# Attention tiles of a head pair in the order 7, 0, 6, 1, 5, 2, 4, 3, with the second score chunk ahead of small turns

## The diff under test

The same tile order holds for all pairs: 7, 0, 6, 1, 5, 2, 4, 3. Within a group of four steps the value products go to PSUM places sorted by tile, and the normalising multiply is cut into runs of neighbouring tiles (two for 0, 1, 6, 7 and one for 2, 3, 4, 5). Where a step of two chunks follows a step of one, its second chunk is issued ahead of the smaller step's turn, on TensorE and VectorE; ScalarE's exponentials of such a step are held until the smaller step's turn copies are done (`scalar_order`). The transposes of the reciprocals go behind the second slot of an iteration instead of ahead of it.

```diff
--- before.py
+++ after.py
@@ -235,10 +235,19 @@
 N_STEPS = STEP_PAIRS * TILES
 
 
+TILE_ORDER = (7, 0, 6, 1, 5, 2, 4, 3)
+
+
+def group_places(group):
+
+    tiles = sorted(TILE_ORDER[group % 2 * 4:group % 2 * 4 + 4])
+    return {tile: place for place, tile in enumerate(tiles)}
+
+
 def attention_step(m):
 
     pair, k = divmod(m, TILES)
-    return pair, (k if pair % 2 else TILES - 1 - k)
+    return pair, TILE_ORDER[k]
 
 
 def score_chunks(m):
@@ -249,6 +258,25 @@
 
 CHUNKS = [(m, c) for m in range(N_STEPS) for c in range(len(score_chunks(m)))]
 CHUNKS_PER_PAIR = len(CHUNKS) // STEP_PAIRS
+
+
+def second_early(m):
+
+    return m < N_STEPS and len(score_chunks(m)) > 1 and len(score_chunks(m - 1)) == 1
+
+
+def scalar_order(schedule):
+
+    out, held = [], []
+    for ev in schedule:
+        if ev[0] == "scores" and ev[2] and ev[1] > 1 and second_early(ev[1]):
+            held.append(ev)
+            continue
+        out.append(ev)
+        if ev[0] == "turn":
+            out += held
+            held = []
+    return out
 
 
 def mixer_schedule():
@@ -261,16 +289,18 @@
             attention.append((("values", m - 1), 0.3 * (attention_step(m - 1)[1] + 1) + 0.5))
             if m % 4 == 0:
                 attention.append((("att", m // 4 - 1), 0))
+        if m and second_early(m + 1):
+            attention.append((("scores", m + 1, 1), 0.45))
         attention.append(("slot", 0))
         if m < N_STEPS:
             attention.append((("turn", m), 0.3 * (attention_step(m)[1] + 1) + 0.5))
             if m % 4 == 3:
                 attention.append((("rz", m // 4), 0))
-        if m + 1 < N_STEPS and len(score_chunks(m + 1)) > 1:
+        if m + 1 < N_STEPS and len(score_chunks(m + 1)) > 1 and not (m and second_early(m + 1)):
             attention.append((("scores", m + 1, 1), 0.45))
+        attention.append(("slot", 0))
         if m < N_STEPS and m % 4 == 3:
             attention.append((("zt", m // 4), 0.5))
-        attention.append(("slot", 0))
     pieces = []
     phases = (TILES + 1) * DN_LAG
     for phase in range(phases):
@@ -756,10 +786,17 @@
         def chunks_before(m, c=0):
             return CHUNKS.index((m, c))
 
-        def att_place(group):
-
-            pair, i = attention_step(4 * group)
-            return mixT_at[:, pair, i // 4 * 512:(i // 4 + 1) * 512].rearrange("p (c n) -> p c n", c=4)
+        def att_runs(group):
+
+            pair = attention_step(4 * group)[0]
+            places = group_places(group)
+            runs = []
+            for tile, place in places.items():
+                if runs and runs[-1][0] + runs[-1][2] == tile:
+                    runs[-1][2] += 1
+                else:
+                    runs.append([tile, place, 1])
+            return [(mixT_at[:, pair, tile * P:(tile + n) * P].rearrange("p (c n) -> p c n", c=n), place, n) for tile, place, n in runs]
 
         block = ctx.enter_context(nc.Block())
 
@@ -1153,6 +1190,7 @@
                 elif ev[0] == "values":
                     m = ev[1]
                     pair, i = attention_step(m)
+                    place = group_places(m // 4)[i]
                     if m == 0:
                         pe.wait_ge(act_took, len(STEPS) - 4)
                     elif m % 4 == 0:
@@ -1162,7 +1200,7 @@
                     for b in range(i + 1):
                         for hh in range(2):
                             j = hh * (i + 1) + b
-                            last = mm(ps[HD * hh:HD * hh + HD, PV, i % 4 * P:(i % 4 + 1) * P],
+                            last = mm(ps[HD * hh:HD * hh + HD, PV, place * P:(place + 1) * P],
                                       v_tok[:, b, pair * P + hh * HD:pair * P + (hh + 1) * HD],
                                       probT[:, j * P:(j + 1) * P], start=(b == 0), stop=(b == i))
                     last.then_inc(s_values, 1)
@@ -1750,8 +1788,11 @@
                     g = ev[1]
                     v.wait_ge(s_values, 4 * g + 4)
                     v.wait_ge(*taken(first_turn[("z", g)]))
-                    tt(att_place(g), flipped(ps[:, 3, :].rearrange("p (c n) -> p c n", c=4)),
-                       flipped(rzb.rearrange("p (c n) -> p c n", c=4)), ALU.mult).then_inc(s_att, 1)
+                    for to, place, n in att_runs(g):
+                        cols = slice(place * P, (place + n) * P)
+                        last = tt(to, flipped(ps[:, 3, cols].rearrange("p (c n) -> p c n", c=n)),
+                                  flipped(rzb[:, cols].rearrange("p (c n) -> p c n", c=n)), ALU.mult)
+                    last.then_inc(s_att, 1)
 
 
             v.wait_ge(ffn_in, 32)
@@ -2156,7 +2197,7 @@
                       ACT.Copy).then_inc(d_act, 1)
 
             idx = 0
-            for ev in SCHEDULE:
+            for ev in scalar_order(SCHEDULE):
                 if ev[0] == "v":
                     if FIRST_V + ev[1] - FIRST_CHUNK < TILES:
                         chunk_exp(FIRST_V + ev[1] - FIRST_CHUNK)
@@ -2168,13 +2209,14 @@
                     if c + 1 < len(score_chunks(m)):
                         continue
                     i = attention_step(m)[1]
+                    place = group_places(m // 4)[i]
                     L = (i + 1) * P
                     act.wait_ge(s_max, chunks_before(m, c) + 1)
                     if m % 4 == 0 and m >= 8:
                         act.wait_ge(s_rz, m // 4 - 1)
                     for hh in range(2):
                         f(prob[m % 2][:, hh, 0:L], prob[m % 2][:, hh, 0:L], ACT.Exp, bias=nmx[:, m % 2, hh:hh + 1],
-                          accum_out=Z[:, m // 4 % 2, i % 4 * 2 + hh:i % 4 * 2 + hh + 1]).then_inc(s_exp, 1)
+                          accum_out=Z[:, m // 4 % 2, 2 * place + hh:2 * place + hh + 1]).then_inc(s_exp, 1)
                 elif ev[0] == "dn":
                     dn(ev[1], ev[2])
                 elif ev[0] == "turn":
```

## The program it belongs to

```python
h = rms_norm(x); p = h @ w_in
mixed = concat([gated_deltanet(...),        # 4 heads of 64, chunks of 64
                dilated_attention(...),     # 8 heads of 64, causal
                conformer_conv(...)])
x = x + mixed @ w_out
x = x + hierarchical_moe(rms_norm(x), ...)  # 32 experts

# attention: three dilated windows, mixed by the softmax of their log-sums
for window, dilation in ((128, 1), (512, 4), (2048, 16)):
    scores = q @ k + bias[bucket(distance)] # causal, within the window
    o, lse = softmax(scores) @ v, logsumexp(scores)
o = sum(softmax(lses) * outs)
```

## The kernel as it stood

| what | value |
|---|---|
| median of 3 runs | 1336.79 us (1334.5 to 1340.18) |
| the profiled execution's own time | 1333.85 us |
| its span | 1332.0 us |
| mean granted TensorE clock | 0.983 |
| PE busy (matmul) | 1249.5 us, 94% |
| DVE busy | 507.0 us, 38% |
| ACT busy | 243.8 us, 18% |
| POOL busy | 189.6 us, 14% |
| chain that ended last | PE 66%, DMA 20%, DVE 6%, issue 3% |

### One profiled run, no edit

How to read it: one execution, slowest core, us unless ns; L and a number is a source line. 1 busy time by engine, 2 the same in 40 slices (tenths; PEclk the granted TensorE clock), 3 DMA queues, 4 the chain that set the end, 5 groups by cost and what they waited for, 6 DMA issues and landing times.

```text
span 1332.0 us, 16674 instructions
## 1 busy us (share of the span) xinstructions
PE 1249.5 (94%) x6320; PEld 625.7 (47%) x6320; DVE 507.0 (38%) x1180; ACT 243.8 (18%) x471; POOL 189.6 (14%) x174
## 2 busy tenths in 40 slices
PE   6999999999999889898999989999999999998994
PEld 3444474455446666665555533334333344433441
DVE  4069696333546666673244533212121111111110
ACT  4000033233114433332111110000000000000000
POOL 2000004332100000100000112221212122121211
PEclk9999999999999999899999999999998999999997
DMA  7010101100111101303542288999999999999981
GB/s 279 0 65 0 63 3 62 47 23 6 52 39 38 37 5 39 107 28 117 212 169 93 83 323 325 409 402 404 409 405 418 407 390 402 398 389 418 417 349 30
DMA packets 52478, 261.84 MB, mean 197 GB/s; under 512 B 22771, under 2 KB 23043, under 8 KB 40108
## 3 DMA queue, kind: packets, MB, share of 16 engines
q1 hardware_dynamic: 42684, 243.74, 45.2%
q0 software_dynamic: 9520, 16.82, 5.2%
q10 hardware_dynamic: 192, 0.18, 0.1%
HBM read 245.96 MB, written 29.93 MB: 207 GB/s over the span
## 4 chain that ended last, share of the span: by engine, by line
PE 66%; DMA 20%; DVE 6%; issue 3%; DVEq 2%; ACT 2%; POOL 0%; SPq 0%; POOLq 0%; ACTq 0%
PE ps L1299 19%; PE ps L1002 11%; PE ps L998 10%; PE ps L1193 8%; DMA arena<-in_ex_down 8%; DMA out<-arena 6%; DMA arena<-h_rows,arena 3%; PE ps L1134 2%; DMA arena<-in_ex_gate 2%; PE ps L1165 2%; PE ps L1150 2%; DVE arena L1714 1%; PE ps L1224 1%; PE ps L1286 1%; DVEq L1475 1%
## 5 line engine op out<-in xcount | busy, mean ns | idle before, releaser
L1299 PE MATMUL ps<-arena 128*32 128x512 f32 (+2 forms) x2496 | 494.1, 603 | 16.0 <-DMA arena<-in_ex_up 6.9
L1299 PEld LDWEIGHTS ps<-arena 128*32 128x32 f32 (+2 forms) x2496 | 173.6, 132 | 296.1 <-issue 291.9
L1002 PE MATMUL ps<-arena 128*128 128x512 f32 x384 | 169.7, 594 | 0.0
L998 PE MATMUL ps<-arena 128*128 128x512 f32 x320 | 137.6, 593 | 0.0
L1877 DVE TENSOR_TENSOR arena<-arena,ps 128x512 f32<-128x512 f32 x23 | 15.8, 689 | 276.1 <-PE ps L1299 275.9
L2369 POOL DMA_INDIRECT out<-arena x38 | 60.7, 1597 | 383.6 <-DMA out<-arena 203.8
L1193 PE MATMUL ps<-arena 128*128 128x512 f32 x256 | 113.3, 596 | 0.8 <-DVE arena L1753 0.8
L1002 PEld LDWEIGHTS ps<-arena 128*128 128x128 f32 x384 | 71.1, 190 | 81.2 <-issue 79.6
L998 PEld LDWEIGHTS ps<-arena 128*128 128x128 f32 x320 | 60.8, 190 | 76.6 <-issue 76.6
L1883 DVE TENSOR_SCALAR arena<-ps,arena 128x1024 f32<-128x1024 f32 x23 | 29.5, 1284 | 150.3 <-PE ps L1299 145.8
L1193 PEld LDWEIGHTS ps<-arena 128*128 128x128 f32 x256 | 47.9, 191 | 54.8 <-issue 53.5
(11 more groups left out here) (317 smaller groups left out, 1135.7 us busy)
## 6 DMA issues: line engine op xcount, KB each, us to landing
arena<-in_ex_gate SPq DMA_DIRECT2D x32, 2048.0 KB, 24.0
arena<-in_ex_up SPq DMA_DIRECT2D x32, 2048.0 KB, 21.5
arena<-in_ex_down SPq DMA_DIRECT2D x32, 2048.0 KB, 24.8
arena<-in_w_in SPq DMA_DIRECT2D x5, 2048.0 KB, 7.9
arena<-in_x SPq DMA_DIRECT2D x16, 512.0 KB, 6.2
arena<-bias_by_distance SPq DMA_DIRECT2D x4, 1024.0 KB, 5.5
arena<-in_w_out SPq DMA_DIRECT2D x8, 512.0 KB, 7.4
out<-arena SPq DMA_DIRECT2D x8, 512.0 KB, 2.6
```

Source lines behind the costliest of these rows:

```text
L998: last = mm(ps[:, bank, :], w[:, k, col:col + P], hT[:, k, m * 512:(m + 1) * 512], **f)
L1002: last = mm(ps[:, bank, :], hT[:, k, m * P:(m + 1) * P], w[:, k, 0:512], **f)
L1299: last = mm(ps[r0:r1, to, :], rowsT[:, k, r0:r1], weights[buf][:, k, cols], start=(k == 0), stop=(k == n_k - 1))
```

## Expected

The prediction took TensorE to bound the stretch where the change acts, with only its idle time able to shrink. Its terms, 2 + 5 - 2.5 = 4.5 us saved, took 1336.8 to about 1332 us, range 1320 to 1344.

## On the chip

Slower: a run takes 0.57% more time than it did.

The changed kernel took 1343.08 us (median of 14 runs, 1338.56 to 1348.55), the kernel before beside it 1337.04 us (14 runs). The ratio is 1.0057, 95% interval 1.0042 to 1.0071: slower by 0.57%, where 1332 us was forecast. The profiled execution took 1345.72 us with a span of 1343.9 us.

A forecast was written before the change was run, and what follows sets the result against it.

The forecast's parts named there:

- TensorE bounds the stage, its own work stays, only idle time can change: Where the change acts, TensorE is busy 7.45 to 9.75 of ten us; no work added or dropped, idle time can shrink.
- 5 us from the clusters of small steps: Where small steps stand together, mixing gives each small step's chain a large neighbour to hide behind: 5 us saved.
- About 2 us of new waits: At a large step after a small one, second chunk and exponentials stand behind only small work: about 2 us lost.
- The 0.5 us for extra pieces of the normalising multiply: In the normalising multiply, extra pieces were to cost 0.5 us.
- Perhaps 2 of the 4.9 us: At the turning of the reciprocals, an extra slot ahead takes perhaps 2 us off a 4.9 us wait.
- The way to the other side: 15 large steps after small ones each wait 1 us: 15 us new against 7 saved, 1345 us; no separate chance.

The follow-up runs named there:

- the first four experiments: Changed kernel with: old tile order back, 1336.79 us; no early second chunk, 1342.36; small steps' exponentials late on ScalarE, 1331.65; that on VectorE too, 1342.64.

## Looking back

### Why the prediction missed

**The main cause.** In the mixed order, a small step's exponentials stand in ScalarE's queue ahead of the turn copies of the large step before it (its transposed probabilities, copied out of PSUM), and wait there for their own maximum. TensorE's transposes waited 11.0 us for ScalarE's copies, against 2.0 us before. With those exponentials alone moved behind the copies, on ScalarE only, the kernel took 1331.65 us against 1343.08 us, and that wait was 3.4 us. With the tile order alone put back it took 1336.79 us, a ratio of 1.0008 to the kernel before.

The trace shows the queue's behaviour: at one such step ScalarE sat idle 2.68 us for a maximum, ran the exponentials, and only then the copies of two DeltaNet pieces and the turn copy, for which TensorE had waited 1.84 us; with the exponentials listed later the same copies ran first, and TensorE waited 0.25 us. The Trainium skill, "PSUM — Partial Sum Buffer", section "Engine vs sequencer instructions", says that "ScalarE/VectorE/GpSimdE queues are strict FIFO". By that rule, an instruction that waits holds all behind it; the trace agrees.

**The time itself.** 1343.08 us lies inside the range given (1320 to 1344 us), at its upper end, but the forecast was 4.5 us faster and the kernel became slower by 0.57%.

**TensorE bounds the stage, its own work stays, only idle time can change.** Right in part. Its idle time in the stage (from 378 us to the first matmul of the output projection) went from 29.8 to 35.7 us. But the same work also took longer at a lower clock, 0.93 against 0.96 in the profiled executions, and the prediction had no term for that. In 26 executions of the kernel before, timed beside four of the experiments, those with a mean clock of 0.982 to 0.984 took 1332.3 to 1336.7 us and those at 0.973 to 0.975 took 1339.3 to 1342.4 us. The changed kernel's mean clock over 14 executions was 0.9769 against 0.9798. A fit over the executions of these two kernels and of the first four experiments gives 0.83 us for each 0.001 of the clock, so the clock carries about 2.5 us of the 7.5 us between the means. That is an estimate, and it takes the clock as a cause of its own, though the waits may be what lowers it. At equal clock the loss remains: two executions of the changed kernel at 0.982 and 0.983 took 1338.6 and 1340.0 us.

**"5 us from the clusters of small steps."** There was something to gain there, but the 5 us was not worked out from a row. In the trace of the kernel before, all 4.0 us that the value products waited lie at small steps, while all 12.8 us that the transposes waited lie at steps on the tiles 4 to 7. Two weak windows of the kernel before, among large steps, were passed over (length, busy us and instructions of PE, PEld, DVE, ACT, POOL, then clock, DMA share, GB/s):

```profile
530.00:540.00 10.00, 7.93 (x96) 6.37 (x96) 6.52 (x22) 4.65 (x12) 0.61 (x1) 1.00 0.09 15
...
610.00:620.00 10.00, 6.39 (x82) 5.41 (x80) 4.84 (x14) 4.44 (x8) 1.12 (x1) 1.00 0.01 2
```

In the changed kernel the value products' wait fell from 4.0 to 1.1 us, so 2.9 us of the 5 came, and more than that was lost elsewhere. With the small steps' exponentials late on ScalarE and the second chunk not early, the mixed order took 1327.96 us (ratio 0.9938, 8.3 us by the ratio); the same lateness in the old order gave 1.0004. So the mixed order does gain. But between those two kernels the gain is not in idle time (26.6 and 24.9 us in their profiled stages) but in busy time at a higher clock (207.6 and 222.2 us), and why stays open.

**"About 2 us of new waits", from a large step whose chain stands behind a small turn.** This is the step that failed, in kind and in size. It looked at a large step that follows a small one, and should have asked what a small step does to the large one before it. The wait came at a large step that has a small one behind it, whose exponentials sit in front of the large step's copies: 9.0 us more for ScalarE's copies. What was feared for the large step hardly shows: in the changed kernel no transpose waited for an exponential (1.8 us in the kernel before), and with the second chunk put back behind the small turn, where it has the least cover, that wait was 0.5 us and the ratio 1.0048, against 1.0057, with overlapping intervals. The 0.5 us for extra pieces of the normalising multiply cannot be seen: VectorE was busy with it for 5.8 us instead of 5.5.

**"Perhaps 2 of the 4.9 us" from the extra slot ahead of the turning of the reciprocals.** Over the whole stage that wait was 5.3 us. In the old order the slot did take 2 us off it, down to 3.3 us, with no gain in time that can be seen. In the changed kernel the wait rose to 6.7 us, because the early second chunk stands on VectorE ahead of the reciprocals and the copies: the same kernel without the early chunk waited 0.9 us.

**The way to the other side** (each of 15 large steps after a small one waits 1 us for its exponential or for VectorE's copies behind the early chunk, 1345 us) named nearly the right time by luck. VectorE's copies were waited for as long as before (9.1 us against 9.0). The copies that cost were ScalarE's, behind an exponential.

**What the trace of the kernel before had already shown.** ScalarE's exponentials waited 72.9 us for their maximum. That was harmless while little stood behind them that TensorE needed: holding those of the small steps back in the old order gained nothing (ratio 1.0004). It fell to 41.3 us in the changed kernel, and yet cost more, since what stood behind them was needed.

### What to carry to other kernels

Before reordering steps of unequal size, write down each engine's queue for one large and one small step, and look at which waiting instruction comes ahead of copies that the bounding engine needs; a wait that is free between equal steps can cost between unequal ones. Hold such an instruction back on the one engine where it is in the way: on ScalarE alone that gave 11.4 us, while the same move on VectorE too, where the read also frees a PSUM bank, lost it all again (1342.64 us). When a change has several parts, time them apart: here the mixed order at its best was worth 0.6%, the exponentials' place in one queue took more than all of it, and the early second chunk showed no gain in either pairing.

### What was not expected of the hardware

The granted clock in the stage moved with the order of the work, and not with TensorE's idle time in sum. No named wait of TensorE in the changed kernel's stage was longer than 2.6 us, and yet the clock there was 0.93, with one window of 10 us at 0.69. The stage of the old order with late exponentials idled least of all, 24.9 us, at 0.93; the kernel before idled 29.8 us at 0.96. The mixed order without the early chunk went from 0.91 to 0.98 when ScalarE's exponentials alone were moved; its stage went from 254.5 to 234.2 us, while the idle time fell by only 5.2 us (31.7 to 26.6). These two profiled executions are the slowest and the fastest of six each, but the clock of the whole kernel moved in the mean of the six as well, from 0.974 to 0.982. One kernel alone spreads as far from run to run (the kernel before from 0.973 to 0.985). What makes the clock fall was not tested by itself. The two whole-stage windows, first with the exponentials in front and then late:

```profile
378.00:632.50 254.50, 222.76 (x1873) 155.81 (x1872) 150.29 (x463) 90.70 (x219) 15.32 (x18) 0.91 0.12 38
```

```profile
378.00:612.20 234.20, 207.63 (x1874) 145.46 (x1873) 150.06 (x463) 90.11 (x219) 15.37 (x18) 0.98 0.13 42
```

The work is the same, and the busy time is 15.1 us shorter: a busy figure taken at another clock is not a constant of the kernel.
